# Even attention steps over two heads at a time in a two-layer diffusion trunk

### What is the reference?

```python
def softmax_sink(s, sink, groups, rep):
    ...
    sk = sink.astype(jnp.float32).reshape(groups, rep, 1, 1)
    m = jnp.maximum(jnp.max(s, axis=-1, keepdims=True), sk)
    e = jnp.exp(s - m)
    return e / (jnp.sum(e, axis=-1, keepdims=True) + jnp.exp(sk - m))

def even_mixer(h, w_in, conv_w, a_log, dt_bias, sink, out_norm, w_out, ctx):
    ...
    ob = rmsnorm(ob, out_norm) * jax.nn.silu(gate_b.reshape(bsz, seq, B_HEADS, B_DV))
    out = jnp.concatenate([oa.reshape(bsz, seq, A_Q), ob.reshape(bsz, seq, B_VW)], axis=-1) @ w_out
    return out, new_ctx
```

### What does the change do?

The loops go over 20 pairs `p` of heads instead of 40 heads. The negated maximum, the sum, the reciprocal and the scaling take both heads in one instruction. The sink's exponential takes both heads, and a new VectorE addition makes its argument. Both heads' turned probabilities have one copy, into a tile of two heads. Both products with the values lie in one PSUM bank, two banks taking turns by pairs. The statistics, norm and modulation parts, which stood at single steps, stand at the ends of the pairs; seven `gains` stand in one pair.

```diff
--- before.py
+++ after.py
@@ -301,7 +301,7 @@
     MROW = place("mod_rows", [512], R_T + 4 * al(TW))
     SM = [place(f"scores{s}", [512], R_F + 1024 + 512 * s) for s in range(2)]
     PR = [place(f"probs{s}", [512], R_F + 2048 + 512 * s) for s in range(2)]
-    PT = [place(f"probs_t{s}", [512], R_F + 3072 + 512 * s) for s in range(2)]
+    PT2 = [place(f"probs_t{s}", [2, 512], o) for s, o in enumerate((R_F + 3072, R_T + 1152))]
     ASM = place("attn_small", [256], R_F + 4096)
     OA = [place(f"o_attn{s}", [512], R_F + 512 * s) for s in range(2)]
 
@@ -489,17 +489,17 @@
     def abv(kind):
         return ABC[:, :].rearrange("p (t d k h) -> p t d k h", d=2, k=2, h=4)[:, :, :, kind, :]
 
-    def att_copy_a(act, u):
-
-        t, h = ALLU[u]
-        c0, c1 = att_local(t)
-        act.wait_ge(S("a_turned"), u + 1)
-        if u >= 2:
-            act.wait_ge(S("a_pv"), u - 1)
-        act.activation(PT[u % 2][:, c0:c1], PS[:, 1024 + 512 * (u % 2) + c0:1024 + 512 * (u % 2) + c1], ACT.Copy
-                       ).then_inc(S("a_pt"), 1)
-
-
+    ALLP = ALLU[0::2]
+    NP = len(ALLP)
+
+    def att_copy_a(act, p):
+
+        c0, c1 = att_local(ALLP[p][0])
+        act.wait_ge(S("a_turned"), p + 1)
+        if p >= 2:
+            act.wait_ge(S("a_pv"), p - 1)
+        src = PS[:, 1024:2048].rearrange("p (g c) -> p g c", g=2)
+        act.activation(PT2[p % 2][:, :, c0:c1], src[:, :, c0:c1], ACT.Copy).then_inc(S("a_pt"), 1)
 
     CSC, CTP, COUT = 4 * 512, 6 * 512, PS[:, 7 * 512 + 256:7 * 512 + 384]
 
@@ -986,27 +986,28 @@
                 act.wait_ge(S("oa_turned"), i + 1)
                 act.activation(Hh[:, 0:4, TILES[t]:TILES[t] + P], q4(bank(6)), ACT.Copy).then_inc(S(sem), 1)
 
-            for u, (t, h) in enumerate(ALLU):
-                s = u % 2
+            for p, (t, c) in enumerate(ALLP):
                 c0, c1 = att_local(t)
-                act.wait_ge(S("a_max"), u + 1)
-                if u >= 2:
-
-                    act.wait_ge(S("a_turned"), u - 1)
-                act.activation(PR[s][:, c0:c1], SM[s][:, c0:c1], ACT.Exp, bias=ASM[:, 64 + u:65 + u],
-                               scale=A_HD ** -0.5, accum_out=ASM[:, 128 + u:129 + u]).then_inc(S("a_exp"), 1)
-                act.activation(ASM[:, 192 + u:193 + u], SNK[:, h:h + 1], ACT.Exp, bias=ASM[:, 64 + u:65 + u]
-                               ).then_inc(S("a_sink"), 1)
-                if u >= 1:
-                    att_copy_a(act, u - 1)
-                if u in (2, 3):
-                    if u == 2:
-                        act.wait_ge(S("mod_done"), KD + MPARTS)
-                    hi(N0_EVEN_OUT + u - 2)
-                on_step(u)
-                if u % 8 == 3 and t != ATT[0]:
+                act.wait_ge(S("a_max"), p + 1)
+                if p:
+                    act.wait_ge(S("a_turned"), p)
+                for s in range(2):
+                    u = 2 * p + s
+                    act.activation(PR[s][:, c0:c1], SM[s][:, c0:c1], ACT.Exp, bias=ASM[:, 64 + u:65 + u],
+                                   scale=A_HD ** -0.5, accum_out=ASM[:, 128 + u:129 + u]).then_inc(S("a_exp"), 1)
+                act.wait_ge(S("a_sink_below"), p + 1)
+                act.activation(ASM[:, 192 + 2 * p:194 + 2 * p], ASM[:, 192 + 2 * p:194 + 2 * p], ACT.Exp).then_inc(S("a_sink"), 1)
+                if p:
+                    att_copy_a(act, p - 1)
+                if p == 1:
+                    act.wait_ge(S("mod_done"), KD + MPARTS)
+                    hi(N0_EVEN_OUT)
+                    hi(N0_EVEN_OUT + 1)
+                on_step(2 * p)
+                on_step(2 * p + 1)
+                if p % 4 == 1 and t != ATT[0]:
                     att_out(ATT.index(t) - 1, "oa_hi")
-            att_copy_a(act, len(ALLU) - 1)
+            att_copy_a(act, NP - 1)
             att_out(NT - 1, "oa_hi")
 
             def out_proj(n0, tag, l):
@@ -1483,19 +1484,20 @@
                 step(dve.tensor_tensor(dst, dst, CT[:, C_COS:C_COS + 4, :].rearrange("p a b -> p (a b)"), ALU.mult))
                 return dve.tensor_tensor(dst, dst, ROT[:, :], ALU.add)
 
-            def att_scale(u):
-
-                t, h = ALLU[u]
+            def att_scale(p):
+
+                t, c = ALLP[p]
                 i = ATT.index(t)
-                dve.wait_ge(S("a_sink"), u + 1)
-                step(dve.tensor_tensor(ASM[:, u:u + 1], ASM[:, 128 + u:129 + u], ASM[:, 192 + u:193 + u], ALU.add))
-                step(dve.reciprocal(ASM[:, u:u + 1], ASM[:, u:u + 1]))
-                dve.wait_ge(S("a_pv"), u + 1)
-                if u % 8 == 0 and i >= 2:
+                u = 2 * p
+                dve.wait_ge(S("a_sink"), p + 1)
+                step(dve.tensor_tensor(ASM[:, u:u + 2], ASM[:, 128 + u:130 + u], ASM[:, 192 + u:194 + u], ALU.add))
+                step(dve.reciprocal(ASM[:, u:u + 2], ASM[:, u:u + 2]))
+                dve.wait_ge(S("a_pv"), p + 1)
+                if p % 4 == 0 and i >= 2:
                     dve.wait_ge(S("oa_turned"), i - 1)
-                q0 = (4 + u % 2) * 512 + 64 * h
-                dve.tensor_scalar(OA[i % 2][:, 64 * h:64 * h + 64], PS[:, q0:q0 + 64], ASM[:, u:u + 1], None, ALU.mult
-                                  ).then_inc(S("oa_scaled"), 1)
+                out = OA[i % 2][:, :].rearrange("p (g c d) -> p c g d", g=2, d=A_HD)[:, c]
+                dve.tensor_tensor(out, bank(4 + p % 2, P).rearrange("p (g d) -> p g d", g=2),
+                                  ASM[:, u:u + 2].unsqueeze(2).broadcast_to([P, 2, A_HD]), ALU.mult).then_inc(S("oa_scaled"), 1)
 
             def att_lo(i):
                 t = ATT[i]
@@ -1503,33 +1505,39 @@
                 dve.tensor_tensor(Hl[:, 0:4, TILES[t]:TILES[t] + P], q4(bank(6)),
                                   Hh[:, 0:4, TILES[t]:TILES[t] + P].bitcast(F32), ALU.subtract).then_inc(S("oa_lo"), 1)
 
-            for u, (t, h) in enumerate(ALLU):
-                s = u % 2
+            for p, (t, c) in enumerate(ALLP):
                 c0, c1 = att_local(t)
-                dve.wait_ge(S("a_scores"), u + 1)
-                if u >= 2:
-                    dve.wait_ge(S("a_exp"), u - 1)
-                dve.tensor_tensor_reduce(SM[s][:, c0:c1], PS[:, 512 * s + c0:512 * s + c1],
-                                         CT[:, C_AMASK:C_AMASK + 4, :].rearrange("p a b -> p (a b)")[:, c0:c1],
-                                         1.0, SNK8[:, h:h + 1], ALU.add, ALU.max, ASM[:, u:u + 1]).then_inc(S("a_rowmax"), 1)
-                dve.wait_ge(S("a_rowmax"), u + 1)
-                dve.tensor_scalar(ASM[:, 64 + u:65 + u], ASM[:, u:u + 1], -A_HD ** -0.5, None, ALU.mult).then_inc(S("a_max"), 1)
-                if u >= 2:
-                    att_scale(u - 2)
-                if u % 8 == 4 and t != ATT[0]:
+                dve.wait_ge(S("a_scores"), p + 1)
+                for s in range(2):
+                    u, h = 2 * p + s, c + 4 * s
+                    if p:
+                        dve.wait_ge(S("a_exp"), u - 1)
+                    dve.tensor_tensor_reduce(SM[s][:, c0:c1], PS[:, 512 * s + c0:512 * s + c1],
+                                             CT[:, C_AMASK:C_AMASK + 4, :].rearrange("p a b -> p (a b)")[:, c0:c1],
+                                             1.0, SNK8[:, h:h + 1], ALU.add, ALU.max, ASM[:, u:u + 1]).then_inc(S("a_rowmax"), 1)
+                u = 2 * p
+                dve.wait_ge(S("a_rowmax"), u + 2)
+                dve.tensor_scalar(ASM[:, 64 + u:66 + u], ASM[:, u:u + 2], -A_HD ** -0.5, None, ALU.mult).then_inc(S("a_max"), 1)
+                dve.wait_ge(S("a_max"), p + 1)
+                dve.tensor_tensor(ASM[:, 192 + u:194 + u], ASM[:, 64 + u:66 + u],
+                                  SNK[:, :].rearrange("p (g c) -> p c g", g=2)[:, c], ALU.add).then_inc(S("a_sink_below"), 1)
+                if p >= 2:
+                    att_scale(p - 2)
+                if p % 4 == 2 and t != ATT[0]:
                     att_lo(ATT.index(t) - 1)
-                if u == 0:
+                if p == 0:
                     mod_rows(MROUNDS - 1)
-                if u == 3:
+                if p == 1:
                     mod_out(MROUNDS - 1)
-                if u in (3, 4):
-                    w_rest(N0_EVEN_OUT + u - 3)
-                if 5 <= u < 12:
-                    i = u - 4
-                    gains(i // 4, i // 2 % 2, 1 + i % 2)
+                    w_rest(N0_EVEN_OUT)
+                    w_rest(N0_EVEN_OUT + 1)
+                if p == 2:
+                    for i in range(1, 8):
+                        gains(i // 4, i // 2 % 2, 1 + i % 2)
                 on_step(u)
-            att_scale(len(ALLU) - 2)
-            att_scale(len(ALLU) - 1)
+                on_step(u + 1)
+            att_scale(NP - 2)
+            att_scale(NP - 1)
             att_lo(NT - 1)
             def add_square(tag, m, b):
 
@@ -2028,61 +2036,63 @@
                         pe.matmul(bank(7, HW), ONES, ONSQ[h % 2][:, hf * HW:hf * HW + HW], start=True, stop=True
```

(76 more changed lines are left out.)

### What did one profiled run look like?

The page is one execution under the profiler, slowest core; times in us unless marked ns, Lnnn a source line. Parts: engine busy times, 40 slices in busy tenths (PEclk is TensorE's granted clock), DMA queues, the critical chain, the costliest instruction groups (busy, mean ns, idle before and its releaser), DMA issues.

```text
span 2091.4 us, 35905 instructions
## 1 busy us (share of the span) xinstructions
PE 1912.5 (91%) x14532; PEld 1754.7 (84%) x14532; DVE 950.6 (45%) x1608; ACT 801.0 (38%) x1377; POOL 87.8 (4%) x144
## 2 busy tenths in 40 slices
PE   5899999998897999999999778999988999999995
PEld 2899877776786999999999676677778999999995
DVE  1543344445645655235543634434346553255534
ACT  2545322224734444124443433444335442144422
POOL 0000233330000000000000000000000000000000
PEclk9999999999988999999999899999999999999998
DMA  6222445442011222222222111001021222122211
GB/s 258 71 63 61 163 156 179 164 162 75 1 41 41 60 80 82 69 60 74 76 66 75 27 37 26 19 22 47 21 61 45 76 74 80 58 73 77 86 55 50
DMA packets 213030, 157.47 MB, mean 75 GB/s; under 512 B 19674, under 2 KB 205244, under 8 KB 206652
## 3 DMA queue, kind: packets, MB, share of 16 engines
q1 hardware_dynamic: 212924, 155.96, 24.0%
HBM read 152.50 MB, written 3.44 MB: 75 GB/s over the span
## 4 chain that ended last, share of the span: by engine, by line
PE 82%; DVE 7%; ACT 4%; issue 3%; POOL 2%; DMA 1%; SPq 0%; ACTq 0%; DVEq 0%; POOLq 0%
PE ps L1703 58%; PE ps L1745 7%; PE ps L1927 3%; PE ps L1776 2%; PE ps L1781 2%; PE ps L2186 2%; PE ps L2187 2%; POOL level_b L697 1%; DMA w_mod_first<-in_w_mod 1%; DVE x_t L1219 1%; ACT c_probs L1141 1%; DVE c_small L1668 1%; PE ps L1724 1%; PE ps L2062 1%; ACT w_hi L750 1%
## 5 line engine op out<-in xcount | busy, mean ns | idle before, releaser
L1703 PE MATMUL ps<-h_hi,w_hi 128*128 128x322 f32 x2000 | 464.8, 314 | 16.4 <-DVE w_lo L1174 9.1
L750 ACT ACTIVATE w_hi<-w_raw 128x1024 fp32r<-128x1024 f32 (+2 forms) x189 | 196.8, 1043 | 715.5 <-PE ps L1703 649.7
L1703 PE MATMUL ps<-h_lo,w_hi 128*128 128x322 f32 x2000 | 463.2, 313 | 0.0
L1703 PE MATMUL ps<-h_hi,w_lo 128*128 128x322 f32 x2000 | 460.3, 311 | 0.0
L1174 DVE TENSOR_TENSOR w_lo<-w_raw,w_hi 128x1024 fp32r<-128x1024 f32 (+2 forms) x189 | 227.5, 1205 | 421.1 <-ACT w_hi L750 420.9
L1703 PEld LDWEIGHTS ps<-h_hi,w_hi 128*128 128x128 f32 x2000 | 339.0, 190 | 19.2 <-DVE w_lo L1174 11.9
L1703 PEld LDWEIGHTS ps<-h_lo,w_hi 128*128 128x128 f32 x2000 | 340.5, 190 | 0.0
L1703 PEld LDWEIGHTS ps<-h_hi,w_lo 128*128 128x128 f32 x2000 | 340.1, 190 | 0.0
L1703 PE MATMUL ps<-g_hi,w_hi 128*128 128x322 f32 x528 | 123.0, 315 | 9.9 <-DVE w_lo L1174 9.9
L1703 PE MATMUL ps<-g_hi,w_lo 128*128 128x322 f32 x528 | 122.7, 314 | 0.0
L1703 PE MATMUL ps<-g_lo,w_hi 128*128 128x322 f32 x528 | 122.2, 313 | 0.0
(11 more groups left out here) (323 smaller groups left out, 2784.2 us busy)
## 6 DMA issues: line engine op xcount, KB each, us to landing
w_raw<-in_ffn_w_up SPq DMA_DIRECT2D x88, 512.0 KB, 3.7
w_mod_raw<-in_w_mod SPq DMA_DIRECT2D x40, 1024.0 KB, 5.8
w_raw<-in_ffn_w_down SPq DMA_DIRECT2D x32, 704.0 KB, 4.3
w_raw<-in_ev_w_in SPq DMA_DIRECT2D x18, 512.0 KB, 3.6
w_mod_first<-in_w_mod SPq DMA_DIRECT2D x8, 1024.0 KB, 15.9
w_raw<-in_ev_w_out SPq DMA_DIRECT2D x8, 512.0 KB, 3.5
w_raw<-in_od_w_out SPq DMA_DIRECT2D x8, 512.0 KB, 3.5
w_raw<-in_od_w_in SPq DMA_DIRECT2D x5, 512.0 KB, 3.9
```

What stands on the lines that cost most here:

```text
L750: act.activation(WH[slot][:, 0:k, :], RAW[slot][:, 0:k, :], ACT.Copy).then_inc(w_hi, 1)
L1703: last = pe.matmul(out, w_of(k, wi), x_of(k, xi, i), start=(k == 0 and p == 0), stop=(k == ks - 1 and p == 2))
```

### How fast was the old version?

| what | value |
|---|---|
| time, median of 3 (lowest to highest) | 2097.92 us (2097.61 to 2099.64) |
| the profiled execution's own time | 2093.16 us |
| its span | 2091.4 us |
| TensorE matmul busy | 1912.5 us, 91% |
| VectorE busy | 950.6 us, 45% |
| ScalarE busy | 801.0 us, 38% |
| mean granted TensorE clock | 0.965 |
| first and last start of the stage's exp on probabilities | 495.6 and 582.5 us |

### Faster or slower?

Run time went up by 0.76%.

The kernel after took 2115.27 us (median of 4 runs, 2112.65 to 2117.31) against 2098.78 us for the kernel before (4 runs, 2097.61 to 2101.56): a ratio of 1.0076, 95% interval 1.0058 to 1.0094, or 16.5 us slower by the medians. The forecast was 2108, range 2097 to 2120.

A forecast was written before the change was run, and what follows sets the result against it. TensorE was taken to set the pace, busy 78.87 of the stage's 96 us. About 14 us lost to statistics and 1 to output turns, against 3 and perhaps 2 saved, net about 10 us: 2108 us, range 2097 to 2120.

The forecast's parts named there:

- The chain: Pairs with a delta-norm statistics matmul run all in series: 6.8 us instead of 4.9, about 14 us over eight pairs.
- The context tile: The prompt's tile, four pairs of one key tile: 3 us saved on VectorE, perhaps 2 more from fewer ScalarE instructions.
- The output turns: Turns of the attention output, now waiting for a scaling of their own step: another 1 us.
- The coarse hand-overs: In windowed attention, exp waits for both turns of the pair before, next turns for both heads' joint copy; no separate size.
- pairing itself pays little: In windowed attention, fewer ScalarE and VectorE instructions pay little while TensorE is the limit; every matrix multiplication stays.
- The strongest case for the other side: ScalarE and VectorE run ahead, statistics waits fall into TensorE's idle time; stage about 5 us earlier, 2093 us; faster, chance 0.14.

### Why was the prediction right, and where its sum was off?

**The main cause is the place of the delta norm's statistics matmul in TensorE's list.** By heads, it stood one step behind the Square or Ln that it needs; by pairs, it ends the same step, behind an input that ScalarE makes last. TensorE takes its list in order, so it stood idle for 16.9 us in eight places where the kernel before has no wait for this matmul. Two runs on one chip that differ in this alone, with the weight splits apart in both, took 2113.07 us with the matmul in the same pair and 2099.51 us with it one pair later: 13.6 us. The kernel before with only this matmul one head earlier, and nothing paired, went to 2114.84 us from 2096.66 us.

**The chain was forecast as it happened, and sized too low.** The prediction had TensorE's wait for the end of ScalarE's step, then scores, reductions and the next exp in series: 6.8 us for such a pair at 512 keys. In the pair from the exp at 551.82 us to the exp at 560.47, the four parts took 3.2 us to the end of the Square (3.4 forecast), 1.4 for the statistics matmul (0.4), 2.0 for the scores (1.1) and 2.1 to the next exp (1.9): 8.65 us. The step that failed is the size of TensorE's two parts. The eight pairs with statistics grew by 20.2 us in sum, where about 14 had been priced.

**First, TensorE's clock was left out of the sum.** Behind the idle stretches the granted clock goes to half (0.50 in the whole context tile): eight of the ten windows of 10 us from 490 to 590 us show means between 0.67 and 0.93, where the kernel before showed 0.99 to 1.00 up to 580 us, and one pair's scores took 2.01 us instead of 1.09. The Trainium skill says in "TensorE: Matmul & The Clock Gate", section on the HAM clock gate, that "the default state is throttled, and activity releases the throttle"; the trace agrees, with 0.73 in the window that holds the wait of 2.17 us ahead of those scores. The statistics matmul was priced too low at full clock as well: in the kernel before 0.7 us pass from its start to the next scores. With constant matmuls put into the idle stretches, order and waits for inputs unchanged, the clock stayed at full speed from 510 to 590 us, the stage was 5.4 us shorter and the time 2109.45 us, 13.3 over the kernel before on its chip where the kernel after lay 16.5 over. That share is not settled: the intervals of the two ratios overlap, and most of the 5.4 us lie in the context tile, of which more below.

**Second, the weight splits were priced at nothing.** They stand in one pair now: VectorE waits 3.15 us for ScalarE's halves, works 2.36 us on its own, and only then reduces the next scores. That made the first statistics wait 5.3 us, and its pair grew by 5.9 us; with the splits in two pairs the wait was 2.5.

```profile
501.52 2.36 DVE L1175 TENSOR_TENSOR w_lo<-w_raw,w_hi 128x1024 fp32r<-128x1024 f32 x2 [3.15 <-ACT w_hi L750]
```

With the statistics one pair later, taking the splits apart is worth 4.3 us (2103.76 and 2099.51 us on one chip, all runs of the one above all of the other). With the statistics left where the change put them no gain is resolved: 16.4 us over the kernel before, against 16.5.

**The context tile went the other way, and this is the largest miss.** A gain of 5 us from fewer small instructions was forecast; from its first scores to the output projection the time went from 17.4 to 21.9 us. The windows of this stretch in the kernel before, in the kernel after, with constant matmuls ahead of the statistics, and with the weight splits in two pairs (busy us and instructions of PE, PEld, DVE, ACT and POOL, then the clock):

```profile
570.32:587.74 17.42, 12.30 (x64) 8.50 (x64) 12.27 (x60) 10.98 (x41) 0.00 (x0) 0.77 0.00 0
...
585.20:607.06 21.86, 17.30 (x80) 14.83 (x79) 10.69 (x48) 9.29 (x31) 0.00 (x0) 0.50 0.00 1
...
585.38:603.19 17.81, 11.30 (x79) 9.47 (x79) 10.57 (x48) 9.22 (x31) 0.00 (x0) 0.83 0.00 0
...
585.46:603.27 17.81, 11.29 (x80) 9.47 (x79) 10.60 (x48) 9.23 (x31) 0.00 (x0) 0.82 0.00 0
```

The last three have the same instructions in this tile, and 4.1 us go with the clock, 0.50 against 0.83 and 0.82; these are single executions. Even at the higher clock there is no gain on the kernel before. Twelve VectorE instructions went, as forecast, but VectorE's busy time fell by 1.6 us and not 3, and ScalarE's by 1.7. At the tile's start TensorE still owes the products of two pairs of the wide tile, where it owed those of two heads before; that this deeper backlog eats the saving is argued from the order, not shown.

**The output turns cost what was priced, or a little more.** The prediction added 1 us because they wait for a scaling of their own step. Before, four of the five did not wait and the last waited 0.54 us; now all five wait 0.45, 2.3 us in all. One of them before and after:

```profile
541.25 0.61 PE L1776 MATMUL ps<-consts,o_attn 128*128 128x128 f32 x4
...
548.35 0.66 PE L1784 MATMUL ps<-consts,o_attn 128*128 128x128 f32 x4 [0.45 <-DVE o_attn L1499]
```

**The coarse hand-overs are not the main cause.** With the statistics late and the splits apart, all the pairing still in place, the time was 2099.51 us, ratio 1.0007 (0.9992 to 1.0023) to the kernel before. The forecast that pairing itself pays little held for the time, but two opposite changes stand behind it: the latent tiles' pairs became 4.7 us shorter in sum, and the context tile 5.5 us longer, at a clock of 0.59.

**The nearness of the number is in part luck.** Forecast were 14 us for the statistics, 1 for the output turns and 5 gained in the context tile, 10 in all. In the trace it is 20.2 for the pairs with statistics, 4.4 lost in the context tile, and 3.5 gained in the other pairs, for which nothing had been forecast: 21.1 us more for the stage in these two executions, 16.5 by the medians. The time lay in the range because the range reached 12 us above the forecast.

**The strongest case for the other side did not come about.** It let ScalarE run ahead until the statistics waits fell into idle time. ScalarE could not: its exp waits for the turns and the maximum, and it stood idle for 4.87 us behind one such wait.

### What carries over to other kernels?

When a software pipeline is made coarser, side work that rides in its steps must keep its distance from its input in whole steps: list for each such instruction what it waits for and on which side of the step that is made, and move it a step later if the two fall together. Here a short wait on TensorE, which takes its list in order, cost the wait, the chain behind it and, where the clock fell (2.01 us for scores of 1.09), slower matmuls after it. Count pairs with and without side work apart; their mean hides which of the two changed.

### What did the runs show of the hardware?

Moving one small matmul one place earlier, with nothing else changed, cost more than the idle time that it made: in the attention by single heads, waits of 12.6 us for this matmul and a time 18.2 us longer, with a window of 10 us at a granted clock of 0.50. And a float32 matmul of 128x256 constants stood in the trace as two instructions, six of them taking 2.86 us at full clock, so a filling meant for a wait of 1.84 us came out about one and a half times as long.
